# Expert stage: the residual added per slot, rows written by indirect transfers, routing and experts in one block

**Profiler page.** One profiled execution on the slowest core, in us unless ns is written; L12 is line 12 of the kernel. 1 busy time (PEld: TensorE's weight loads), 2 busy tenths in 40 slices (PEclk: granted clock), 3 DMA queues, 4 the chain that ended last, 5 costly groups with the idle time before them and its releaser, 6 DMA issues. The chain is left out here.

```text
span 1848.2 us, 28212 instructions
## 1 busy us (share of the span) xinstructions
PE 1548.8 (84%) x9312; PEld 1224.3 (66%) x9312; DVE 1154.3 (62%) x1673; ACT 831.7 (45%) x1079; POOL 255.0 (14%) x350
## 2 busy tenths in 40 slices
PE   3899999989968988877414599759999999999997
PEld 2799998555547765554302477547887787788786
DVE  4243342564323656656797734467899789889788
ACT  4132231343424634433202423435776677677575
POOL 0100002443110025654420000010000000000000
PEclk9999999999965769989657699869999999999999
DMA  5844458999633548996100563149999999999996
GB/s 161 227 145 132 144 143 147 176 160 150 91 80 62 212 85 187 212 206 166 22 0 4 160 228 127 66 153 324 354 358 319 336 367 325 346 376 331 324 366 251
DMA packets 325268, 370.73 MB, mean 201 GB/s; under 512 B 193829, under 2 KB 227906, under 8 KB 314834
## 3 DMA queue, kind: packets, MB, share of 16 engines
q1 hardware_dynamic: 309506, 326.66, 58.4%
q0 software_dynamic: 14544, 43.01, 10.3%
q10 hardware_dynamic: 1152, 0.26, 0.1%
HBM read 361.79 MB, written 19.47 MB: 206 GB/s over the span
## 5 line engine op out<-in xcount | busy, mean ns | idle before, releaser
L154 DVE TENSOR_TENSOR w_low<-w_raw,w_high 128x2048 fp32r<-128x2048 f32 x212 | 484.7, 2290 | 115.6 <-ACT w_high L150 115.0
L150 ACT CAST w_high<-w_raw 128x2048 fp32r<-128x2048 f32 x212 | 405.3, 1916 | 196.0 <-PE ex_A L161 98.0
L159 PE MATMUL ex_A<-w_high,ex_XT_high 128*128 128x512 f32 x512 | 204.5, 399 | 0.0
L160 PE MATMUL ex_A<-w_low,ex_XT_high 128*128 128x512 f32 x512 | 203.0, 397 | 0.0
L161 PE MATMUL ex_A<-w_high,ex_XT 128*128 128x512 f32 x512 | 202.8, 396 | 0.0
L159 PE MATMUL proj_acc<-w_in_high,hT_high 128*128 128x296 f32 x448 | 135.2, 302 | 14.0 <-DVE w_in_low L154 14.0
L450 POOL DMA_DIRECT2D cmp_pages<-in_cache_kv_cmp x128 | 87.6, 688 | 384.1 <-issue 384.1
L160 PE MATMUL proj_acc<-w_in_low,hT_high 128*128 128x296 f32 x448 | 135.1, 302 | 0.0
L161 PE MATMUL proj_acc<-w_in_high,hT_low 128*128 128x296 f32 x448 | 134.8, 301 | 0.0
L573 PE MATMUL cmp_zps<-cmp_xT,cmp_w1s 128*128 128x512 f32 (+1 forms) x288 | 119.4, 570 | 10.3 <-DVE cmp_xT L627 6.7
L154 DVE TENSOR_TENSOR w_in_low<-w_in_slot,w_in_high 128x1184 fp32r<-128x1184 f32 x56 | 76.5, 1390 | 80.2 <-ACT w_in_high L150 80.2
(11 more groups left out here) (526 smaller groups left out, 2819.4 us busy)
## 6 DMA issues: line engine op xcount, KB each, us to landing
w_raw<-in_expert_w SPq DMA_DIRECT2D x196, 1024.0 KB, 5.3
w_in_slot<-in_w_in SPq DMA_DIRECT2D x56, 592.0 KB, 4.9
cmp_pages<-in_cache_kv_cmp POOLq DMA_DIRECT2D x128, 128.0 KB, 7.7
cmp_pages<-in_cache_kv_cmp SPq DMA_DIRECT2D x128, 128.0 KB, 6.6
w_raw<-in_w_out SPq DMA_DIRECT2D x16, 1024.0 KB, 7.0
sel_k_rows<-in_cache_kv_sel POOLq DMA_DIRECT2D x64, 128.0 KB
sel_k_rows<-in_cache_kv_sel SPq DMA_DIRECT2D x64, 128.0 KB, 3.7
sel_v_rows<-in_cache_kv_sel SPq DMA_DIRECT2D x64, 128.0 KB, 3.6
```

The lines of the kernel that those rows point to most:

```text
L150: return copy(high.bitcast(F32R), x)
L154: return dve.tensor_tensor(low.bitcast(F32R), x, high, ALU.subtract)
L159: pe.matmul(out, r(a_high), r(b_high), start=start, stop=False)
L160: pe.matmul(out, r(a_high), r(b_low), start=False, stop=False)
```

**Timings so far.**

| what | value |
|---|---|
| time, median of 3 runs (lowest to highest) | 1849.82 us (1848.37 to 1851.28) |
| span of the profiled execution | 1848.2 us |
| TensorE matmul busy | 1548.8 us (84%) |
| VectorE busy | 1154.3 us (62%) |
| ScalarE busy | 831.7 us (45%) |
| GpSimd busy | 255.0 us (14%) |
| read from / written to HBM | 361.79 MB / 19.47 MB |

**Reference program.**

```python
x = x + merge_mixers(o_a, o_b, o_c, lp)
x = x + hier_moe(rms_norm(x, lp['norm_ffn']), lp)

def hier_moe(h, lp):
    x = h.reshape(Bn * T, D)
    g_logits = (x @ lp['router_group_w'] + lp['router_group_b']).astype(jnp.float32)
    g_star = jnp.argmax(g_logits, axis=-1)                 # one of 4 groups for each token
    ...
    top_v, top_i = lax.top_k(e_logits, INNER_TOP_K)        # two of the 4 experts of that group
    ...
    hid = jax.nn.silu(jnp.einsum('nd,edf->nef', x, lp['expert_w1'])) * jnp.einsum('nd,edf->nef', x, lp['expert_w3'])
    y = jnp.einsum('nef,efd->nd', hid * gate[:, :, None], lp['expert_w2'])
```

**Patch.**

- The two blocks become one (`phase_moe`); VectorE's routing work is split into parts and put in another order: the one-hot groups first, then at once the slots and token ids of item 0 (`first_places`) and its gather, then the plan, two weight splits and the first rows, and only then the ranks, the gates and the slots of all items.
- The rows stored for the gather are the residual rows themselves, stored at the start of the block; the norm's factor goes into the silu's scale and into the gates (a fifth gate column).
- At the end of an item VectorE adds the gathered residual (a copy of it, made by ScalarE in chunk 2) to the result in slot order, and GpSimd writes the 128 rows with two indirect transfers, one to the prompt's output and one to the sample's; rows that don't belong there lie out of bounds and are skipped.
- `give_back`, the additions to the tokens, the turned one-hot matrix and the last stores are gone.

```diff
-            for t in range(3):
-                sp.wait_ge(scaled, t + 1)
-                sp.dma_start(dram(io["h2_rows"], ...), m.h2[:ROWS[t], t, :]).then_inc(m.h2_out, 16)
+            for t in range(3):
+                sp.dma_start(dram(io["h2_rows"], ...), m.x1[:ROWS[t], t, :]).then_inc(m.h2_out, 16)
...
 # GpSimd
-            with pool.Fori(0, count(pool)) as w:
-                pool.wait_ge(x_made, w * 4 + 4)
-                fetch(w + 1)
+            with pool.Fori(0, items) as w:
+                pool.wait_ge(x_made, w * 4 + 4)
+                pool.wait_ge(res_ready, w + 1)
+                fetch(w + 1, w * 2 + 2)
+                pool.wait_ge(rows_ready, w + 1)
+                pool.wait_ge(y_added, w * 4 + 8)
+                pool.wait_ge(paused, w * 2 + 3)
+                pool.tensor_tensor(pause[:], eps[:1], eps[:1], ALU.mult).then_inc(paused, 1)
+                for out, rows, at in ((io["y_prompt"], SEQ, to_prompt), (io["y_sample"], NTS, to_sample)):
+                    pool.indirect_dma_start(out=dram(out, 0, (D, rows), (1, D)), out_offset=bass.IndirectOffsetOnAxis(ap=at[:, :1], axis=0),
+                                            in_=view(ysb[:], (1, D)), in_offset=None, bounds_check=rows - 1, oob_is_err=False).then_inc(y_sent, 16)
+                pool.wait_ge(y_sent, w * 32 + 32)
+                pool.sem_inc(rows_free, 1)
...
 # TensorE, in the loop over the 48 chunks n
-                        if n in BACK_AT:
...
-                            give_back(u, B[:, u % 2, :]).then_inc(back, 1)
+                        if n == 1:
+                            pe.wait_ge(rt.gates_ready, 1)
+                            for t in range(3):
+                                mm = pe.matmul(B[:, 1, :NE + 1], Dm[:ROWS[t], t, :], m.gate5[:ROWS[t], t, :], start=(t == 0), stop=(t == 2))
+                            mm.then_inc(g_made, 1)
-                        if n == PLACES_AT:
-                            pe.wait_ge(added, w * 12 + 12)
-                            for t in range(3):
-                                mm = pe.transpose(B[:, 0, t * P:t * P + ROWS[t]], Dm[:ROWS[t], t, :], I[:ROWS[t], :ROWS[t]])
-                            mm.then_inc(D_turned, 1)
-            items = count(pe)
-            pe.wait_ge(x_low, items * 4 + 4)
-            for n in range(12):
...
-                give_back(n, (A if n % 4 < 2 else B)[:, n % 2, :]).then_inc(last_back, 1)
...
 # ScalarE
+                    if n == 2:
+                        act.wait_ge(y_added, w * 4 + 4)
+                        act.copy(Xres, X).then_inc(res_ready, 1)
-                for c in range(4):
-                    split_high(act.copy, yh[:, c, :], Y[:, c, :]).then_inc(y_high, 1)
...
 # VectorE: the order ahead of the loop, and the end of an item
-            places(0)
-            dve.sem_inc(y_low, 4)
-            take_ids(0)
-            for n in range(RING):
-                split(0, n)
+            first_places()
+            dve.wait_ge(counted, 1)
+            v.mark(dve.tensor_copy(rt.pos[:], view(pps, (4, 3), (1, 4))))
+            v.link(dve.tensor_copy(rt.cnt[:], cps))
+            take_ids(0)
+            dve.sem_inc(y_added, 4)
+            route_plan(dve, v, m, rt)
+            split(0, 0)
+            split(0, 1)
             for q in range(4):
                 split_x(0, q)
+            rank(le[:], 12, rk[:])
+            v.link(ts(rt.sel[:], rk[:], 1.5, None, ALU.is_lt))
+            route_gates(dve, v, m, rt)
+            split(0, 2)
+            split(0, 3)
+            route_slots(dve, v, m, rt)
...
+                dve.wait_ge(free, used("w2", NE - 1, w))
+                dve.wait_ge(res_ready, w + 1)
                 for c in range(4):
-                    dve.wait_ge(y_high, w * 4 + (c + 1))
-                    split_low(dve, ysb[:, c, :], Y[:, c, :], yh[:, c, :]).then_inc(y_low, 1)
+                    dve.tensor_tensor(ysb[:, c, :], Y[:, c, :], Xres[:, c * 512:(c + 1) * 512], ALU.add).then_inc(y_added, 1)
                 split(w, CHUNKS + AHEAD)
-            for n in range(12):
-                dve.wait_ge(last_back, n + 1)
-                add_back(n, (A if n % 4 < 2 else B)[:, n % 2, :], last_added)
```

More of the change, by code:

```diff
@@ L2112, in squares, with route_plan @@
     return last
-def phase_route(nc, m, io):
+def route_plan(dve, v, m, rt):
+    tt, ts, red = dve.tensor_tensor, dve.tensor_scalar, dve.tensor_reduce
+    cnt, nt, nx, start, wst, actv, big = rt.cnt, rt.nt, rt.nx, rt.start, rt.wst, rt.actv, rt.big
+    v.mark(ts(nt[:], cnt[:], 0.5, None, ALU.is_gt))
+    v.link(ts(nx[:], cnt[:], 128.5, None, ALU.is_gt))
+    v.link(tt(nt[:], nt[:], nx[:], ALU.add))
+    v.link(ts(nx[:], cnt[:], 256.5, None, ALU.is_gt))
+    v.link(tt(nt[:], nt[:], nx[:], ALU.add))
+    v.mark(ts(nt[:, 0:1], nt[:, 0:1], 1.0, None, ALU.max))
+    v.link(dve.memset(start[:, 0:1], 0.0))
+    for g in range(1, 4):
+        v.link(tt(start[:, g:g + 1], start[:, g - 1:g], nt[:, g - 1:g], ALU.add))
+    v.link(tt(wst[:], view(m.const("iota"), (1, ITEMS), (0, 4)), view(start[:], (0, ITEMS), (1, 4)), ALU.subtract))
+    v.mark(ts(actv[:], wst[:], -0.5, None, ALU.is_gt))
+    v.link(tt(view(big[:, 0, 0, :], (4, ITEMS), (1, 4)), wst[:], view(nt[:], (0, ITEMS), (1, 4)), ALU.is_lt))
+    v.link(tt(actv[:], actv[:], view(big[:, 0, 0, :], (4, ITEMS), (1, 4)), ALU.mult))
+    v.link(tt(wst[:], wst[:], actv[:], ALU.mult))
+    v.link(red(rt.w_t[:], wst[:], AX_X, ALU.add))
+    v.link(tt(wst[:], actv[:], view(m.const("group4"), (0, ITEMS), (1, 4)), ALU.mult))
+    v.link(red(rt.w_g[:], wst[:], AX_X, ALU.add))
+    v.mark(ts(rt.plan[:, :ITEMS], rt.w_g[0:1, :], 4.0, None, ALU.mult))
+    v.mark(red(rt.plan[:, 6:7], nt[0:1, :], AX_X, ALU.add))
+    v.link(dve.memset(rt.plan[:, 7:8], 0.0))
+    dve.tensor_copy(m.plan[:], rt.plan[:]).then_inc(rt.plan_ready, 1)
@@ new lines, in route_slots @@
+def route_slots(dve, v, m, rt):
+    tt, ts, red = dve.tensor_tensor, dve.tensor_scalar, dve.tensor_reduce
+    big, actv, oh, pos, has, w_t = rt.big, rt.actv, rt.oh, rt.pos, rt.has, rt.w_t
+    v.link(tt(pos[:], pos[:], oh[:], ALU.mult))
+    slot = view(m.slot[:], (SLOTS, 3), (1, ITEMS))
+    for t in range(3):
+        v.mark(tt(big[:, t], view(actv[:, 0, :], (4, ITEMS), (1, 4)), view(pos[:, t, :], (0, ITEMS), (1, 4)), ALU.mult))
+    v.wait()
+    v.mark(dve.memset(m.slot[:], -1.0))
+    v.wait()
+    v.link(red(slot, big[:], AX_X, ALU.add))
+    for t in range(3):
+        v.mark(tt(big[:, t], view(actv[:, 0, :], (4, ITEMS), (1, 4)), view(oh[:, t, :], (0, ITEMS), (1, 4)), ALU.mult))
+    v.wait()
+    v.link(red(has[:], big[:], AX_X, ALU.add))
+    v.link(ts(w_t[:], w_t[:], float(P), None, ALU.mult))
+    v.link(tt(slot, slot, view(w_t[:], (0, 3), (1, ITEMS)), ALU.subtract))
+    v.link(ts(slot, slot, 1.0, None, ALU.add))
+    v.link(tt(slot, slot, has[:], ALU.mult))
+    v.link(ts(slot, slot, -1.0, None, ALU.add))
@@ new lines, in route_gates @@
+def route_gates(dve, v, m, rt):
+    tt, red = dve.tensor_tensor, dve.tensor_reduce
+    eg, ex, gs, gp, es, gt = rt.eg, rt.ex, rt.gs, rt.gp, rt.es, rt.gt
+    dve.wait_ge(rt.exps, 1)
+    v.mark(red(gs[:], eg[:], AX_X, ALU.add))
+    v.link(tt(ex[:], ex[:], rt.sel[:], ALU.mult))
+    v.mark(dve.reciprocal(gp[:], gs[:]))
+    v.link(red(es[:], ex[:], AX_X, ALU.add))
+    v.mark(tt(gp[:], gp[:], rt.rstd[:], ALU.mult))
+    v.link(dve.reciprocal(es[:], es[:]))
+    v.link(tt(ex[:], ex[:], view(es[:], (1, 12), (0, 4)), ALU.mult))
+    v.link(tt(gt[:], ex[:], view(rt.oh[:, 0, :], (1, 12), (0, 4)), ALU.mult))
+    v.mark(dve.tensor_copy(m.gate5[:, :, NE], rt.rstd[:]))
+    v.link(red(m.gate5[:, :, :NE], view(gt[:, 0, :], (16, 3), (1, 4), (4, 4)), AX_X, ALU.add))
+    tt(m.gate5[:, :, :NE], m.gate5[:, :, :NE], view(gp[:], (1, 3), (0, 4)), ALU.mult).then_inc(rt.gates_ready, 1)
@@ L2118, in phase_route, with phase_moe @@
+PLACES_AT = 14
+SENT_BY = 8
+class Routing:
+    pass
+def phase_moe(nc, m, io):
     with ExitStack() as ctx:
         sb = lambda n, sh: ctx.enter_context(nc.sbuf_tensor(n, sh, F32))
-        h2T, rw, rb = sb("rt_h2T", [P, KT, T]), sb("rt_w", [P, KT, 32]), m.rt_b
+        rt = Routing()
+        rw, rb = sb("rt_w", [P, KT, 32]), m.rt_b
         fold2, fold = sb("rt_fold2", [P, 64]), sb("rt_fold", [P, 32])
-        tot, rms, rstd, part = sb("ffn_sum", [P, 3]), sb("ffn_rms", [P, 3]), sb("ffn_rstd", [P, 3]), sb("rt_part", [P, T])
+        tot, rms, part = sb("ffn_sum", [P, 3]), sb("ffn_rms", [P, 3]), sb("rt_part", [P, T])
+        rt.rstd = sb("ffn_rstd", [P, 3])
@@ L2129, in phase_route @@
[L2129 to L2135, removed]
+        rk, rt.oh, rt.sel = sb("rt_rank", [P, 12, 4]), sb("rt_onehot", [P, 3, 4]), sb("rt_sel", [P, 12, 4])
@@ new lines, in phase_moe @@
+        mg, rt.eg, rt.gs, rt.gp = sb("rt_mg", [P, 3]), sb("rt_eg", [P, 3, 4]), sb("rt_gs", [P, 3]), sb("rt_gp", [P, 3])
+        me, rt.ex, rt.es, rt.gt = sb("rt_me", [P, 12]), sb("rt_ex", [P, 12, 4]), sb("rt_es", [P, 12]), sb("rt_gate", [P, 12, 4])
```

(183 more changed lines are left out.)

242 lines of the change are left out of this document (14 added, 228 removed).

**Outcome.** Faster: a run takes 1.6% less time than it did.

The kernel after takes 1817.38 us (median of 4 runs, 1813.02 to 1823.45), against 1849.25 us for the kernel before on the same chip: a ratio of 0.9836 with a 95% interval of 0.9802 to 0.9870, or 32 us less, a gain of 1.6% that lies clear of the scatter. The profiled execution took 1821.29 us, its span 1819.6 us.

A forecast was written before the change was run, and what follows sets the result against it. TensorE was taken to set the expert stage's pace, with the transfers having almost nothing left. Gains of 16 us (start), 26 us (items) and 3 us (tail) made 45 us, less about 2 for contention: 1807 us, range 1790 to 1828.

The forecast's parts named there:

- middle term: Expert-stage items: dropping 24 scatter matmuls (5.4 us), transposes and shorter waits saves 6.5 us on each of four items, 26 us.
- 16 us at the start: Routing to first expert matmul: ids directly follow the one-hots, gather at 1196, first matmul at about 1213 instead of 1229.75.
- the tail: From the last write-back at 1834.09 to the span's end: 14 us become some 11 for additions and two writes, 3 us saved.
- contention: Deduction of about 2 us from the 45 us of gains summed over start, items and tail.
- a small part: Items: 143 us each would need 367 GB/s, just under the 374 seen, so a little gain is lost to transfers.
- transposes and shorter waits: Items: the one-hot matrix's transposes and shorter waits around them lift the scatter matmuls' 5.4 us to 6.5 us an item.
- The feared other side: Expert stage: extra transfers throttle the stream to 311 GB/s, items take 169 us, total about 1908 us; chance of slower 0.04.

**Why the prediction was right in its outcome, and wrong in its middle term.**

The forecast was 1807 us, from 16 us at the start (routing up to the first expert matmul), 26 us in the work items, of up to 128 tokens and 48 weight chunks each, and 3 us in the tail behind the last expert matmul, less 2 us for contention. Measured were 1817.38 us, with 20.2, 7.1 and 5.7 us in the profiled executions. That the total came within 10 us is in part luck: 7 us more than forecast at the two ends made up for some of the 19 us that were missing in the middle. The chances had 0.94 for faster; where only a gain of 2% or more counts as faster, the measured 1.6% is the same time, to which 0.02 had been given.

- **The main cause of the gain is the start.** The forecast said that the gather of the first item would follow the group one-hots at once, and it does: the first expert matmul comes 34.8 us after the first routing transpose instead of 55.0 us. With VectorE's ranks, gates, plan and slots put ahead of the token ids again, and all else as after the change, it was 50.4 us: 15.5 of the 20.2 us are the order. The term was set 4 us too small because the gather was costed at its old 10.2 us; it takes 6.3 us, and ends 1.2 us after the next weight load is issued; the two gathers with weight loads beside them, before and with the old order, took 10.2 and 10.1 us. The other 4.7 us were not tried by themselves. In the two traces the slot comparison `ex_D` falls from 3.67 us to 0.68 us, now that GpSimd's memsets no longer run beside it, and the gap from the token ids to the gather's issue from 2.4 us to 0.9 us.
- **The step that failed is that TensorE would keep the pace of the items once the scatter matmuls were gone, with "a small part" lost to transfers.** With only half of each weight chunk loaded in both kernels, the expert stage (first to last expert matmul) is 577.0 us after the change and 598.1 us before it. These 21 us are about what the scatter matmuls alone come to (21.8 us); the 1.1 us an item that the forecast added for transposes and shorter waits did not show. But with all the weights the stage is 592.9 us after and 600.0 us before, 7 us less. So 14 us of the gain, not a small part, are there only without the full weight stream: it costs the kernel after 16 us, and the kernel before 2 us.
- **How it gets lost.** A chunk needed 2.8 us plus 0.5 us of scatter matmuls before, and the start of ScalarE's cast (the first step on a landed chunk) ran 9 to 10 us ahead of TensorE's use through the first chunks of an item. Now a chunk takes 2.8 us, and where the casts wait for landings they come 2.4 to 2.8 us apart, mostly. In the third item the lead is 7.7 us at chunk 4 and 6.3 us behind the first silu, in front of which ScalarE has a residual copy of 1.9 us and two table loads of 1.28 us within four chunks. Chunk 8 then lands late, the lead sinks to 5.5 us, and the stream gives back only 0.7 us of it in the next three chunks; with half weights it was back at 8.6 us. TensorE waits in two places: for the turned hidden rows ahead of chunk 12 (0.9 to 1.6 us an item, nothing with half weights) and for the slot comparison ahead of chunk 15. That the late weights cause these waits through VectorE's order of work is argued from the timelines.
- **Part of it is the clock.** The stop ahead of chunk 15 costs 3.6 to 4.1 us (before, 3.2 to 3.8) and was followed in all four items by about a chunk at a granted clock of 1.2 GHz instead of 2.4 (matmuls 0.43 instead of 0.23 us apart, 2.5 us a chunk). Before, one item of four got off with 0.1 us and one with 1.6 us; with half weights the four lost 0.1 to 2.7 us. So about 5 of the 16 us are this clock, 10.8 us against 5.7, and no run shows how much of that the weights bring about.
- **It takes both, the stream and something that the change put in, and the shares stay open.** With the scatter matmuls taken out of the kernel before, and nothing put in, the stage was 581.5 us with all weights: 18.5 us gained. That leaves 11.4 us to 592.9, of which 2.3 us are the time lost to the low clock (10.8 us against 8.5). No single step undone in the kernel after explains the other 9 us: without the two indirect writes the stage was 590.7 us, without the residual copy 589.8 us, with the old order of the routing 588.5 us; less the time lost to the low clock these are 582.4, 580.7 and 580.6 us, against 582.1 us for the whole change and 573.0 us for the kernel before without scatter matmuls. In the first item alone the old order gave 3.6 us back, of 4.3 that this item takes longer than without scatter matmuls. Without the writes chunk 8 was on time in items 2 to 4, but the stream fell behind two or three chunks later. Without the copy ScalarE reached the table load of the silu early, waited, and ran it at the same place. No two of them were undone together, and the exposed table load was not tried.
- **The tail** was under-sized: 12.9 instead of 18.6 us, 5.7 us and not 3. The forecast counted the 14 us from 1834.09 us to the end as the last write-back, but the step at 1834.09 us is 2.07 us inside it in which the engine waits for nothing that the profile shows: the first scatter matmul starts at 1832.24 us, 2.6 us after the last expert matmul. Without the two writes the tail is 7.2 us, so they cost 5.7 us at the end, not the 10 us of a gather beside weight loads.
- **The feared other side**, writes and gathers that throttle the weights to 311 GB/s, did not come: the DMA engines kept a mean of 355 GB/s, and the stage without the writes was only 2.2 us shorter.

**What to carry to other kernels.**

Work that is taken off the busiest engine of a stream is only worth as much as the next stage of the stream has in hand: read the transfer rate that the shorter period would ask for, and how far the feeding engine runs ahead at the points where it has extra work. Here 374 GB/s over an undisturbed stretch looked like proof that the stream could hold the pace, but it could hold it only where it had a lead, and had little over to win one back. When stages are compared, take out first what the clock did: a stop of 3 to 4 us was followed by a loss of anything from 0.1 to 2.9 us. The surer gain was at the seam of two stages: of all that the routing computes, the first item needs only its token ids, and these can go first.

**What the runs showed of the hardware.**

- The two table loads of ScalarE in items 2 to 4 are the same in both kernels, 1.28 us each. In the kernel before they start within 0.02 us of the end of the cast ahead of them. In the kernel after the first one starts only when a wait of 0.94 to 1.29 us for TensorE is over, so it runs behind the wait and not inside it. The Trainium skill, page "ScalarE: Activation LUTs", section "What ACT_TABLE_LOAD costs", gives about 1283 ns for the load, which the traces show too, and 1380 ns more for a drain; here the silu starts 1.29 us after the start of its load, and a load right behind a cast starts 0.01 us after that cast ends, so no drain of that size is seen.
- GpSimd and VectorE hinder each other. In the kernel before, three slot comparisons took 3.67 us while memsets of 1.83 and 1.94 us ran, and 0.68 us in the kernel after, without them:

```profile
1203.67 1.83 POOL L2366 MEMSET ex_y_high<- 128x2048 f32 x1
1203.79 3.67 DVE L2557 TENSOR_SCALAR ex_D<-cpack,ex_slot 128x128 f32<-128x128 f32 x3
1205.44 1.94 POOL L2367 MEMSET ex_y<- 128x2048 f32 x1
```

  The Trainium skill, page "SBUF — State Buffer", section "SBUF: two separate sides", tells of one port pair that a GpSimd instruction and certain VectorE instructions hold in turn, each for its whole length, and the trace of the kernel before agrees: the comparisons end at 1207.46 us, the second memset at 1207.38 us. It goes the other way too: GpSimd's pause, one element that elsewhere takes 0.18 us, takes 2.08 us beside a weight split of VectorE, and at the end of the kernel after that lies ahead of the last writes:

```profile
1810.92 2.28 DVE L154 TENSOR_TENSOR w_low<-w_raw,w_high 128x2048 fp32r<-128x2048 f32 x1
1811.17 2.08 POOL L2286 TENSOR_TENSOR ex_pause<-eps 1x1 f32<-1x1 f32 x1 [99.47 <-DVE ex_y L2601]
```
